# Gating and adding the fetched expert rows on GpSimd, and gating the last tile's rows before they go back to tokens

**Trace summary.** The page is one execution under the profiler, slowest core; times in us unless marked ns, Lnnn a source line. Parts: engine busy times, 40 slices in busy tenths (PEclk is TensorE's granted clock), DMA queues, the critical chain, the costliest instruction groups (busy, mean ns, idle before and its releaser), DMA issues.

```text
span 1723.8 us, 30884 instructions
## 1 busy us (share of the span) xinstructions
PE 1672.0 (97%) x9997; PEld 1333.0 (77%) x9997; DVE 1034.9 (60%) x1820; ACT 873.6 (51%) x1499; POOL 667.7 (39%) x426
## 2 busy tenths in 40 slices
PE   7999999999999999999989999999999999999997
PEld 6788787777888877777767888777778887777775
DVE  3126567564451179999860374775635413899997
ACT  2443344445443347788743334454445334587874
POOL 0545564334567621100125554533344765111102
PEclk8999999999999999999999999999999999999999
DMA  8723343344556559999865234334354553999994
GB/s 322 276 93 108 105 147 123 97 178 142 179 192 229 184 186 401 375 369 369 313 224 196 90 109 140 111 122 143 123 184 160 208 201 142 338 387 368 370 363 162
DMA packets 120847, 367.46 MB, mean 213 GB/s; under 512 B 11964, under 2 KB 34044, under 8 KB 120704
## 3 DMA queue, kind: packets, MB, share of 16 engines
q1 hardware_dynamic: 95024, 323.99, 51.8%
q0 software_dynamic: 6624, 24.18, 3.7%
q10 hardware_dynamic: 19056, 17.52, 3.2%
HBM read 341.71 MB, written 23.93 MB: 212 GB/s over the span
## 4 chain that ended last, share of the span: by engine, by line
PE 55%; issue 16%; DVE 14%; POOL 6%; ACT 5%; DMA 3%; SPq 1%; ACTq 0%; DVEq 0%; POOLq 0%
PE G L1340 14%; PE G L1342 13%; PE G L1341 13%; DVE wlo L1860 4%; POOL wlo L810 4%; ACT whi L982 2%; PE O L1397 2%; PE T L1652 2%; PE S L1638 2%; DMA x_scratch<-pA 1%; PE O L1682 1%; DVE pA L1860 1%; DVE pB L1860 1%; PE S L1340 1%; PE S L1342 1%
## 5 line engine op out<-in xcount | busy, mean ns | idle before, releaser
L810 POOL TENSOR_TENSOR wlo<-raw,whi 128x1024 fp32r<-128x1024 f32 x198 | 488.9, 2474 | 564.1 <-ACT whi L974 564.0
L1340 PE MATMUL G<-whi,hhi 128*128 128x512 f32 (+1 forms) x1440 | 579.2, 402 | 11.8 <-DVE wlo L1860 5.2
L1342 PE MATMUL G<-whi,hlo 128*128 128x512 f32 (+1 forms) x1440 | 558.2, 388 | 0.0
L1341 PE MATMUL G<-wlo,hhi 128*128 128x512 f32 (+1 forms) x1440 | 557.8, 387 | 0.0
L1340 PEld LDWEIGHTS G<-whi,hhi 128*128 128x128 f32 x1440 | 270.9, 188 | 90.5 <-DVE wlo L1860 16.1
L1342 PEld LDWEIGHTS G<-whi,hlo 128*128 128x128 f32 x1440 | 270.9, 188 | 57.6
L1341 PEld LDWEIGHTS G<-wlo,hhi 128*128 128x128 f32 x1440 | 271.5, 189 | 46.9
L974 ACT ACTIVATE whi<-raw 128x1024 fp32r<-128x1024 f32 x204 | 214.6, 1054 | 106.2 <-PE G L1342 78.4
L1860 DVE TENSOR_TENSOR wlo<-raw,whi 128x1024 fp32r<-128x1024 f32 x150 | 179.6, 1219 | 6.2 <-ACT whi L982 3.4
L982 ACT ACTIVATE whi<-raw 128x1024 fp32r<-128x1024 f32 x144 | 152.7, 1061 | 32.3 <-PE G L1342 18.4
L982 ACT ACTIVATE whi<-pA 128x1024 fp32r<-128x1024 f32 x72 | 76.4, 1061 | 41.6 <-PE G L1342 23.2
(11 more groups left out here) (384 smaller groups left out, 2408.1 us busy)
## 6 DMA issues: line engine op xcount, KB each, us to landing
raw<-in_units SPq DMA_DIRECT2D x426, 512.0 KB, 5.1
pA<-in_units SPq DMA_DIRECT2D x78, 512.0 KB, 6.1
pB<-in_units SPq DMA_DIRECT2D x72, 512.0 KB, 6.5
h_sorted<-sig POOLq DMA_DIRECT2D x12, 514.0 KB, 7.0
hs<-h_sorted POOLq DMA_DIRECT2D x10, 514.0 KB, 7.8
y_sorted<-yo POOLq DMA_DIRECT2D x10, 512.0 KB, 7.1
bias<-in_nat_bias ACTq DMA_DIRECT2D x16, 256.0 KB, 3.5
kT<-in_units SPq DMA_DIRECT2D x6, 512.0 KB, 4.9
```

The lines of the kernel that those rows point to most:

```text
L810: lo_done.of(nc.gpsimd.tensor_tensor(wlo[:, k, :], raw[:, POS_OF[g] % RAW, :], whi[:, k, :].bitcast(F32), ALU.subtract))
L1340: nc.tensor.matmul(dst, st_hi, mv_hi, start=start, stop=False)
L1341: nc.tensor.matmul(dst, st_hi, mv_lo, start=False, stop=False)
L1342: return nc.tensor.matmul(dst, st_lo, mv_hi, start=False, stop=stop)
```

**Old kernel.**

| what | value |
|---|---|
| time, median of 3 | 1725.68 us (1724.52 to 1726.81) |
| span of the profiled execution | 1723.8 us |
| TensorE busy (PE) | 1672.0 us, 97% |
| VectorE busy (DVE) | 1034.9 us, 60% |
| ScalarE busy (ACT) | 873.6 us, 51% |
| GpSimd busy (POOL) | 667.7 us, 39% |
| mean granted TensorE clock | 0.995 of full |
| chain that ended last | PE 55%, issue 16%, DVE 14%, POOL 6%, ACT 5%, DMA 3% |

**Computes.**

```python
def trunk_layer(x, cond, lp_norm, lp_mix, lp_moe, ctx, lam_init):
    mod = jax.nn.silu(cond) @ w_mod_l + b_mod_l
    sh1, sc1, g1, sh2, sc2, g2 = jnp.split(mod[..., None, :], 6, axis=-1)
    ...
    x = x + g1 * y
    h = rmsnorm(x, norm_ffn_l) * (1.0 + sc2) + sh2
    x = x + g2 * hier_moe(h, *lp_moe)
    return x, new

# hier_moe: top-1 group of four experts, top-2 experts within it
    hid = jax.nn.silu(jnp.einsum('nd,edf->nef', x, w_g)) * jnp.einsum('nd,edf->nef', x, w_u)
    y = jnp.einsum('nef,efd->nd', hid * gate[..., None], w_d)
```

**Change tried.** GpSimd fetches the rows for the tokens into hn, as soon as the store of the last but one tile is back, rather than into yacc once the last tile's weight units have left that buffer. During the last tile it multiplies the fetched rows by the gate rows and adds them to x: six operations of 128x1024. The last tile's own rows are no longer copied by ScalarE. VectorE multiplies each half of them by both gate rows as it leaves PSUM (four operations of 128x512, into spare), the first one once half of the bank is done. TensorE brings the gated rows to tokens with six matmuls, without the identity ones, and VectorE adds each result to x, half by half. The semaphore last_sel is merged into sel_dve.

```diff
--- before.py
+++ after.py
@@ -475,9 +475,10 @@
         q_t, q_hi, q_lo, q_gate = sg("q_t"), sg("q_hi"), sg("q_lo"), sg("q_gate")
         h_out, hs_in, y_out = sg("h_out", 16), sg("hs_in", 16), sg("y_out", 16)
         yo_act, yo_free = sg("yo_act", credit=1), sg("yo_free", credit=1)
-        y_in = [sg(f"y_in{t}", 16) for t in range(TILES)]
+        y_in = sg("y_in", 16)
         sel_dve, gates_dve, sg_pe = sg("sel_dve"), sg("gates_dve"), sg("sg_pe")
-        last_sel, last_selT, last_act, last_pe = sg("last_sel"), sg("last_selT"), sg("last_act"), sg("last_pe")
+        last_selT, last_act, last_pe = sg("last_selT"), sg("last_act"), sg("last_pe")
+        half_pe, ug_dve, xy_pool = sg("half_pe"), sg("ug_dve"), sg("xy_pool")
         layer_end = sg("layer_end", credit=TILES)
         dve_ord, act_ord, pool_ord = sg("dve_ord"), sg("act_ord"), sg("pool_ord")
         cond_in = ctx.enter_context(nc.semaphore("cond_in"))
@@ -637,7 +638,7 @@
 
                 for t in range(TILES):
                     ins = V.tensor_scalar(sel[:, t, :], order[:, 4 + NT:4 + NT + P], rw[:, t, 13:14], None, ALU.is_equal)
-                last_sel.of(ins)
+                sel_dve.of(ins)
 
             return tables
 
@@ -926,12 +927,15 @@
                         rows_out(NT - 2)
                         hs_in.n += NT - 3
                         y_out.n += NT - 3
-                        pool.wait_ge(*e_lo.in_tile(l, NT - 1, UT, RING + TILES - 1))
                         carry(14)
                         for t in range(TILES):
-                            y_in[t].of(nc.gpsimd.indirect_dma_start(
-                                yacc[:, t, :], None, y_sorted, bass.IndirectOffsetOnAxis(ap=slot_at[:, t:t + 1], axis=0)))
-                        need(last_pe, TILES - 1)
+                            y_in.of(nc.gpsimd.indirect_dma_start(
+                                hn[:, t, 0:D], None, y_sorted, bass.IndirectOffsetOnAxis(ap=slot_at[:, t:t + 1], axis=0)))
+                        need(g_in, 3)
+                        need(y_in, TILES - 1)
+                        for t in range(TILES):
+                            own(nc.gpsimd.tensor_tensor(hn[:, t, 0:D], hn[:, t, 0:D], gbc[:, t // 2, :], ALU.mult))
+                            xy_pool.of(nc.gpsimd.tensor_tensor(x[:, t, :], x[:, t, :], hn[:, t, 0:D], ALU.add))
                         yo_free.of(nc.gpsimd.tensor_tensor(dummy[:, 12:13], ones[:, 0:1], ones[:, 0:1], ALU.mult))
 
 
@@ -1267,12 +1271,9 @@
                             if not last:
                                 for n in range(UT, UT + 3):
                                     high(i, n)
-                            act.wait_ge(*e_unit.in_tile(l, i, UT, UT - 1))
-                            act.wait_ge(*yo_free.in_tile(l, i, 1, -1))
-                            if last:
-                                last_act.of(nc.scalar.activation(yo[:, 0:512], S[:, 0, :], ACT.Copy))
-                                yo_act.of(nc.scalar.activation(yo[:, 512:D], S[:, 1, :], ACT.Copy))
-                            else:
+                            if not last:
+                                act.wait_ge(*e_unit.in_tile(l, i, UT, UT - 1))
+                                act.wait_ge(*yo_free.in_tile(l, i, 1, -1))
                                 yo_act.of(nc.scalar.activation(yo[:, :].rearrange("p (h n) -> p h n", h=2), S[:, :, :], ACT.Copy))
 
                         with act.Fori(0, NT - 1) as i:
@@ -1720,7 +1721,7 @@
                                            kk == 0, kk == KD - 1)
                             e_unit.of(mm)
 
-                        def down(i, e, f):
+                        def down(i, e, f, last):
                             n = UNITS.index((e, 4 + f))
                             pe.wait_ge(*e_lo.in_tile(l, i, UT, n))
                             part = slice(e % 2 * P, (e % 2 + 1) * P)
@@ -1729,6 +1730,8 @@
                                            whi[:, n % CONV, hf * 512:(hf + 1) * 512],
                                            wlo[:, n % CONV, hf * 512:(hf + 1) * 512],
                                            e == 0 and f == 0, e == GRP - 1 and f == 1)
+                                if last and (e, f, hf) == (GRP - 1, 1, 0):
+                                    half_pe.of(mm)
                             e_unit.of(mm)
 
                         def turn_hid(i, e):
@@ -1761,13 +1764,13 @@
                                 if u < 4:
                                     gate_up(i, e, u)
                                 else:
-                                    down(i, e, u - 4)
+                                    down(i, e, u - 4, last)
                                 if n in TURN_HID:
                                     turn_hid(i, TURN_HID.index(n))
                                 if n == TURN_NEXT and not last:
                                     turn(i + 1)
                                 if n == LAST_SEL and last:
-                                    need(last_sel, 0)
+                                    need(sel_dve, 1)
                                     for t in range(TILES):
                                         mm = nc.tensor.transpose(O[:, t * P:(t + 1) * P], sel[:, t, :], ident[:, :])
                                     last_selT.of(mm)
@@ -1792,26 +1795,19 @@
                             one_tile(i, False)
                         one_tile(NT - 1, True)
 
-                        def back_to_tokens(t, hf, **flags):
-                            return nc.tensor.matmul(last_bank(t, hf), selT[:, t * P:(t + 1) * P], yo[:, hf * 512:(hf + 1) * 512],
-                                                    **flags)
+                        def back_to_tokens(t, hf):
+                            return nc.tensor.matmul(last_bank(t, hf), selT[:, t * P:(t + 1) * P],
+                                                    spare[:, t // 2, hf * 512:(hf + 1) * 512], start=True, stop=True)
 
                         need(last_act, 0)
-                        need(y_in[1], 0)
-                        nc.tensor.matmul(last_bank(1, 0), ident[:, :], yacc[:, 1, 0:512], start=True, stop=False)
-                        need(last_act, 1)
-                        back_to_tokens(0, 0, start=True, stop=True)
-                        pe.wait_ge(*yo_act.in_tile(l, NT - 1, 1, 0))
-                        last_pe.of(back_to_tokens(0, 1, start=True, stop=True))
-                        nc.tensor.matmul(last_bank(1, 1), ident[:, :], yacc[:, 1, 512:D], start=True, stop=False)
-                        back_to_tokens(1, 0, start=False, stop=True)
-                        last_pe.of(back_to_tokens(1, 1, start=False, stop=True))
-                        need(y_in[2], 0)
-                        for hf in range(2):
-                            nc.tensor.matmul(last_bank(2, hf), ident[:, :], yacc[:, 2, hf * 512:(hf + 1) * 512],
-                                             start=True, stop=False)
-                            mm = back_to_tokens(2, hf, start=False, stop=True)
-                        last_pe.of(mm)
+                        for t in range(TILES):
+                            for hf in range(2):
+                                if (t, hf) == (TILES - 1, 1):
+                                    pe.wait_ge(*yo_act.in_tile(l, NT - 1, 1, 0))
+                                else:
+                                    need(ug_dve, 2 * (t // 2) + hf)
+                                mm = back_to_tokens(t, hf)
+                            last_pe.of(mm)
                         keep_busy(S[:, 0, 0:P], BUSY_END)
 
 
@@ -2257,20 +2253,22 @@
                             one_tile(i, False)
                         one_tile(NT - 1, True)
                     elif s == ("end",):
+                        halves = [slice(hf * 512, (hf + 1) * 512) for hf in range(2)]
                         dve.wait_ge(*g_in.at(l, 3))
                         dve.wait_ge(*m_out.at(l, 5))
+                        need(half_pe, 0)
+                        for c in range(2):
+                            for hf, h in enumerate(halves):
+                                if (c, hf) == (0, 1):
+                                    dve.wait_ge(*e_unit.in_tile(l, NT - 1, UT, UT - 1))
+                                ins = tt(spare[:, c, h], S[:, hf, :], gbc[:, c, h], ALU.mult)
+                                (yo_act if (c, hf) == (1, 1) else ug_dve).of(ins)
                         for t in range(TILES):
-                            halves = [slice(hf * 512, (hf + 1) * 512) for hf in range(2)]
-                            dve.wait_ge(*y_in[t].at(l, 0))
+                            dve.wait_ge(*xy_pool.at(l, t))
                             need(last_pe, t)
-                            if t:
-                                own(*(tt(yacc[:, t, h], last_bank(t, hf), gbc[:, t // 2, h], ALU.mult)
-                                      for hf, h in enumerate(halves)))
-                            else:
```

(7 more changed lines are left out.)

**After the run.** The edit cost 0.74% of the run time.

The kernel after took 1740.3 us (median of 4, 1735.19 to 1741.11), against 1725.16 us before: ratio 1.0074, 95% interval 1.0063 to 1.0086, so about 13 us slower by the ratio; the two medians lie 15.1 us apart. The profiled execution is the fastest of the four, 1735.19 us with a span of 1733.6 us, 9.8 us over the span before. The other three took 1740.26 to 1741.11 us, at a mean granted clock of 0.992 to 0.994 where the profiled one has 0.996.

What follows compares the result with a forecast made beforehand. Two stretches were taken to decide: TensorE's products at each layer's end (9 us saved in two layers) and the last tile, where GpSimd delays VectorE's low halves (20 us lost). Net +11 us: 1737 us, range 1727 to 1748.

Steps and rivals of the forecast that it cites:

- The end phase would be 4.5 us shorter per layer: After a layer's last expert matmul: six f32 products instead of ten, two half adds last; about 4.5 us saved per layer.
- The terms as listed: From the last expert matmul to the layer's end: 0.2 + 0.7 + 6 x 0.87 + 0.3 + 1.3 us.
- little overlap: At the layer's end: an unsized deduction from the forecast end near 1711.9, giving about 4.5 us saved per layer.
- Six GpSimd operations of 2.4 us, 14.4 us per layer, of which about 10 would delay the tile: Last tile of each layer: GpSimd holds up VectorE's low halves, TensorE waits; 10 us delay per layer, 20 in two.
- the 4.5 us that were to vanish: Last tile: of 14.4 us GpSimd work, about 4.5 us hidden in VectorE's lead, its gaps and its PSUM operations.
- Faster, if GpSimd slipped through VectorE's gaps: Last tile, strongest opposing case: weights not held up, 4.5 us per layer kept, 1717 us; chance of faster 0.10.
- The forecast of +11 us: Whole kernel: 20 us of tile delay in two layers against 9 us saved at the layer ends; chance of slower 0.85.

**Why the prediction was right, and what it left out.**

**The main cause.** In the last tile of each layer the weights' low halves on VectorE are what TensorE waits for next. Each is an operation with two SBUF inputs, and while a GpSimd operation on SBUF runs it waits, as GpSimd waits for it. The change puts six GpSimd operations of 128x1024 there. The low half then takes 3.06 to 3.42 us in place of 1.22, and the last tiles end 8.6 and 10.9 us late: 19.5 us lost, of which the shorter end of the layers gives back 9.0. With the six operations cut to one column, and all else as in the changed kernel, the tile was as short as before (24.2 us) and the time 1718 us. With the six added to the old kernel, their results unused, it was 1747.5 us, 22 us more.

- The Trainium skill states it so, in "SBUF — State Buffer", section "SBUF: two separate sides": the port pair that VectorE and GpSimd share is an exclusive lock, taken for the whole instruction by whichever starts first, and a VectorE instruction with two SBUF inputs needs it against a GpSimd one that reads SBUF. The trace agrees: two SBUF inputs, 1.22 us becomes 3.06 or more; one input in PSUM, 0.41 us stays 0.41.

**The end phase would be 4.5 us shorter per layer: right.** It was forecast from ten f32 products at 0.87 us becoming six, and the last block needing two half adds. It went from 11.5 to 7.0 us in both layers. The terms as listed add up to 7.7 us, and the 4.5 us needed the "little overlap" that was named without a size: it was the 0.7 us of the first gating, which began at 1718.55, ahead of the end of the last expert matmul at 1719.14. The early start of the gating and the early fetch did no harm to the tile: without the GpSimd work the last tile took 24.2 us as before, and the whole change gave 7 to 8 us in 1725.

**Six GpSimd operations of 2.4 us, 14.4 us per layer, of which about 10 would delay the tile: right in the sum.** Measured were 8.6 and 10.9 us, 19.5 in both, against 20 forecast. In the first layer the operations began 13.8 us after the tile's first low half behind the row store, in the second 12.8, and there one more of them fell ahead of the last low half. What the forecast did not say is that GpSimd is slowed as well. The six took 19.5 us from start to end where they took 14.3 with the low halves out of the way, since each waits for the low half that is running. The amount of delay is set by the GpSimd operations that find a low half to hold up: five were held in the first layer, 9.1 us longer in all than before, and six in the second, 11.6 us longer. With the three multiplications cut to one column and the three additions left, the tiles were 5.2 and 6.7 us late. So the 4.5 us that were to vanish did not go into VectorE's lead and gaps, which took only 0.5 to 0.7 us. In the first layer the sixth operation found no low half left to hold, and beside the others ran VectorE's operations that read PSUM, 0.41 to 0.48 us each. The 4.5 us were an estimate that no row gave, and that the mean of the two layers came so near to 10 is in part luck.

**Faster, if GpSimd slipped through VectorE's gaps: this did not happen.** In the last tile VectorE has too few gaps, and the engines take strict turns in the trace, so GpSimd neither starves nor stays out of the way. Even moved behind the last low half, where nothing is held up, the six operations took 14.3 us after it, and became the end of the layer themselves: the last add came 13.9 us after the last expert matmul in place of 11.5, and the kernel took 1732.2 us, 7 us more than before.

**The total.** 1737 us was forecast. The ratio of 1.0074 makes 1738 from 1725.2; the median was 1740.3, the profiled execution 1735.2. The forecast of +11 us had no term for TensorE's clock. The windows view of 866 to 900 us, over the end of the first layer and the start of the second, first of the changed kernel and then of the one with the operations behind the last low half (behind the five engines stand the granted clock, the DMA share and GB/s):

```profile
866.00:900.00 34.00, 30.39 (x255) 23.43 (x254) 23.88 (x49) 13.37 (x22) 5.90 (x9) 0.95 0.64 217
```

```profile
866.00:900.00 34.00, 24.43 (x223) 20.06 (x221) 19.63 (x42) 12.21 (x20) 9.82 (x11) 0.85 0.58 197
```

Before the change the mean there was 1.00. A mean of 0.95 is 3.4 of 34 us at 1.2 in place of 2.4 GHz, one of 0.85 is 10 us; it was 0.95 too with the operations cut to one column. From the first layer's last add to the second's last tile it took 809.9 us before and 810.4 in the changed kernel, 811.6 with the operations cut to one column and 812.2 with them behind the last low half; how much of that is the clock's was not measured. The three slower executions of the changed kernel also have lower mean clocks than the profiled one. That their 5 us are the clock's is likely but not shown, since no trace of them exists. The ten executions of the kernel with three operations point the same way: the two at a mean clock of 0.997 took 1725.9 us, those at 0.992 and 0.993 took 1730.2 and 1731.0, though one at 0.995 took 1730.9 as well.

- The Trainium skill, in "TensorE: Matmul & The Clock Gate", Part 1, says that the clock has only these two levels and that idling lowers it. The trace agrees in part: with three operations per tile, waits of TensorE of up to 1.9 us behind the low halves were followed by steps of three matmuls 1.28 us apart instead of 0.69. With six operations the waits were longer, up to 2.1 us, and the granted clock stayed at 1.00 to the end of the second layer's tile.

**What to carry to other kernels.**

An idle GpSimd is no free engine where VectorE works close to TensorE on operations with two SBUF inputs: price each GpSimd operation there as a delay of up to its own length (here 1.4 to 1.9 us of 2.4, as the mean over three or six), and look at the rows of the two engines in the stretch, not at GpSimd's share. The same work is harmless beside VectorE operations that take one of two inputs from PSUM (four gatings of 128x512 took 2.50 us beside it and 2.51 us alone), but then its own length must fit behind something. Shortening a tail by moving its work to an earlier stretch pays only if that stretch has room on the engine that the work really takes, here the path of VectorE and GpSimd to SBUF.

**What the runs showed of the hardware.**

- Where both engines had work queued, VectorE and GpSimd took strict turns: for six operations on GpSimd, starts 3.2 to 3.45 us apart behind the second, which is 2.35 us of its own and about 1 us of the running low half. In these stretches of the changed kernel neither got two of its SBUF operations in a row.
- The waiting shows as busy time: GpSimd's 2.35 us operation is recorded with 3.24 to 3.37 us, and VectorE's 1.22 us with 3.06 to 3.42 (the first one held in the first layer with 2.79). Of the 21.8 us in 23 for which VectorE was busy in the second layer, 11.6 were such waiting.
- Small operations are held as well. Of the six GpSimd operations of 128x1 in a last tile, two met a running low half and took 1.06 and 1.17 us, where one takes 0.19 alone; the six cost the tile nothing that could be seen (24.2 us).
